# The eight attention heads of a hybrid decoder block in the opposite order

### What is the reference?

```python
def reference(x, ...):                       # x: (4, 4096, 1024) float32, one layer
    h = rms_norm(x, norm_g)
    q, k, v, z_a, u, vb, z_b, g_a, g_b = split(h @ w_in)
    # branch A: 8 heads, each with two maps of dimension 64 and values of 128
    s = q.k * 64**-0.5 - slope[head] * distance        # causal; slope[head] = 2**-(head+1)
    p = softmax(s)
    o = (p[:, :, 0] - lam * p[:, :, 1]) @ v
    y_a = rms_norm(o, subln_g) * (1 - lam_init) * silu(z_a)
    # branch B: spatial gating over chunks of 128 positions
    y_b = spatial_gating(gelu(u), gelu(vb), ln_b_g, ln_b_b, w_s, b_s) * silu(z_b)
    merged = sigmoid(g_a) * (y_a @ w_a) + sigmoid(g_b) * (y_b @ w_b)
    return rms_norm(x + merged @ w_out, final_g)
```

### What does the change do?

The list that gives the order of the heads is reversed. Every head keeps its window, its pieces and its steps; the plan of `quanta_of`, which goes by position in the list, follows the new order, and so do the weights' loads, which fetch the two heads of a pair together.

```diff
 NPROJ = 20
-HEADS = [7, 6, 5, 4, 3, 2, 1, 0]
+HEADS = [0, 1, 2, 3, 4, 5, 6, 7]
```

### What did one profiled run look like?

One profiled execution on the slowest core, in us unless ns is written; L12 is line 12 of the kernel. 1 busy time (PEld: TensorE's weight loads), 2 busy tenths in 40 slices (PEclk: granted clock), 3 DMA queues, 4 the chain that ended last, 5 costly groups with the idle time before them and its releaser, 6 DMA issues.

```text
span 1558.7 us, 27682 instructions; the slowest of 8 cores (1535.3 to 1558.7 us)
## 1 busy us (share of the span) xinstructions
PE 1261.8 (81%) x9909; PEld 710.2 (46%) x10020; DVE 566.2 (36%) x1019; ACT 772.1 (50%) x1331; POOL 139.9 (9%) x200
## 2 busy tenths in 40 slices
PE   2448999998998998988886359872599999999874
PEld 1326565565574564645554124431344544444321
DVE  4823323224224324243444435017522312233444
ACT  5712777777777777766556413960133411111222
POOL 0010001102001010011112200000000000000000
PEclk9999999999999999999997579995699999999988
DMA  7870000003000020000000092240124204403144
GB/s 206 239 81 13 1 2 2 1 2 42 1 2 1 1 39 5 2 2 1 2 1 2 13 138 28 28 54 1 41 27 55 28 1 54 55 3 52 68 177 161
DMA packets 61892, 63.60 MB, mean 41 GB/s; under 512 B 2496, under 2 KB 53056, under 8 KB 61760
## 3 DMA queue, kind: packets, MB, share of 16 engines
q0 software_dynamic: 52224, 33.56, 14.2%
q1 hardware_dynamic: 9536, 28.26, 6.4%
HBM read 78.59 MB, written 8.39 MB: 56 GB/s over the span
## 4 chain that ended last, share of the span: by engine, by line
PE 62%; DVE 12%; DMA 8%; issue 7%; ACT 6%; POOL 3%; another core or an unknown queue 1%; DVEq 0%; ACTq 0%; SPq 0%; POOLq 0%
PE psall L542 14%; PE psall L472 10%; PE psall L520 8%; PE psall L478 8%; PE psall L609 7%; PE psall L602 7%; PE psall L494 6%; ACT sb_P L666 4%; DMA sb_xt<-x 3%; POOL sb_P L424 2%; DVE sb_V L808 2%; DMA sb_tC<-x 2%; DVE sb_KT L805 2%; DMA sb_wh<-w_in 1%; DMA out<-sb_tC 1%
## 5 line engine op out<-in xcount | busy, mean ns | idle before, releaser
L666 ACT ACTIVATE sb_P<-psall,sb_bias 128x256 bf16<-128x256 f32 (+4 forms) x850 | 522.6, 663 | 215.4 <-PE psall L494 210.9
L520 PE MATMUL psall<-sb_V,sb_P 128*128 128x130 bf16 x3192 | 281.9, 223 | 42.4 <-POOL sb_P L424 27.1
L520 PEld LDWEIGHTS psall<-sb_V,sb_P 128*128 128x128 bf16 x3192 | 213.1, 99 | 118.0 <-issue 65.3
L542 PE MATMUL psall<-sb_wh,sb_hT_own 128*128 128x512 bf16 x1001 | 222.8, 383 | 6.1 <-DMA sb_wh<-w_in 3.0
L494 PE MATMUL psall<-sb_QT,sb_KT 64*128 64x512 bf16 (+3 forms) x1060 | 182.2, 341 | 1.2 <-DVE sb_V L808 0.9
L542 PEld LDWEIGHTS psall<-sb_wh,sb_hT_own 128*128 128x128 bf16 x1024 | 100.7, 99 | 127.2 <-issue 9.0
L424 POOL TENSOR_TENSOR sb_P<-sb_P,sb_trim 128x256 bf16<-128x256 bf16 x128 | 88.2, 689 | 692.3 <-ACT sb_P L666 692.3
L718 ACT ACTIVATE sb_tA<-psall 128x512 bf16<-128x512 f32 x64 | 38.2, 597 | 178.7 <-PE psall L609 178.7
L609 PE MATMUL psall<-sb_hT_own,sb_wh 128*128 128x512 bf16 x503 | 120.0, 379 | 0.5
L705 ACT ACTIVATE sb_tA<-psall 128x512 bf16<-128x512 f32 x64 | 38.1, 597 | 142.5 <-PE psall L542 142.5
L808 DVE CAST sb_V<-psall 128x512 bf16<-128x512 f32 x64 | 44.3, 692 | 175.7 <-PE psall L478 175.7
(11 more groups left out here) (119 smaller groups left out, 1146.0 us busy)
## 6 DMA issues: line engine op xcount, KB each, us to landing
sb_xt<-x SPq DMA_DIRECT2D x32, 512.0 KB, 5.6
sb_wh<-w_in POOLq DMA_DIRECT2D x24, 512.0 KB, 8.8
sb_tC<-x SPq DMA_DIRECT2D x16, 512.0 KB, 3.6
out<-sb_tC POOLq DMA_DIRECT2D x16, 512.0 KB, 3.0
sb_wK<-w_in POOLq DMA_DIRECT2D x4, 512.0 KB, 9.8
sb_wQ<-w_in POOLq DMA_DIRECT2D x4, 512.0 KB, 11.4
sb_wV<-w_in POOLq DMA_DIRECT2D x4, 512.0 KB, 13.9
sb_wh<-w_a POOLq DMA_DIRECT2D x4, 512.0 KB, 6.5
```

The costliest lines, as they stand in the source:

```text
L520: mm = e.matmul(reg, lhsT=P[n % NP][:, m, i * 128:(i + 1) * 128], rhs=V[p % 2][:, bi, :], start=fresh[ob], stop=False, skip_group_check=True)
L542: mm = e.matmul(bank(b), lhsT=hT_own[:, dc, s * 128:(s + 1) * 128], rhs=WB[wi][:, dc, :], start=(dc == 0), stop=(dc == 7))
L666: ex = e.activation(out=P[n % NP][:, :, a:b], in_=S[:, :, a:b], func=AF.Exp, scale=0.125, bias=bias[:, col:col + 1])
```

### What were the times without the change?

| | us |
|---|---|
| median of 3 runs (lowest to highest) | 1558.1 (1557.89 to 1649.06) |
| profiled execution: time; span of its slowest core | 1560.27; 1558.7 |
| spans of the 8 cores | 1535.3 to 1558.7 |
| TensorE matmuls busy | 1261.8 (81%) |
| ScalarE busy | 772.1 (50%), of it 522.6 the exponentials of L666 |
| VectorE busy | 566.2 (36%) |
| GpSimd busy | 139.9 (9%) |

### Did it help?

The edit cost 0.64% of the run time.

With the heads in the reverse order the kernel takes 1569.19 us (1567.89 us the lowest) against 1559.34 us: the ratio is 1.0064, 95% interval 1.0041 to 1.0086. It became some 10 us slower, not 4 us faster. Each time is the median of four executions, one of them on either side in a slower state of the chip (1724.19 us after, 1649.06 before); the ratio is that of the other three.

A forecast was written before the change was run, and what follows sets the result against it. Head 7 was taken as bound by TensorE with its projection, by ScalarE without: about 21 us saved there, 17 us added in head 0, net -4 us, so 1555 us, between 1544 and 1576.

The forecast's parts named there:

- only the last head counts: Attention: only heads 0 and 7 change; heads 1 to 6 carry a projection either way and keep their times.
- The term of head 0: Head 0, now with a projection: 15 + 34.6 us of TensorE work plus 17 of waits, 67 us; 17 us added.
- The term of head 7: Head 7, now without a projection: ScalarE's 81 us become the bound, 87 us with waits; about 21 us saved.
- the way to the other side: Head 7: TensorE falls to half clock, 64 us become some 128, kernel 1595 us; chance of over 2% slower 0.08.
- short dips of a few us in cost: Head 7: short dips of the clock, held likelier than a lasting half clock, would cost a few us.

### Why was the prediction wrong?

**The main cause.** Only the last head runs without the next head's projection. Reversing the list made head 0 carry one (49.8 to 65.7 us, 15.9 more) and freed head 7 (108.7 to 99.9 us, 8.8 less); with 2 us more in heads 1 to 3 the attention grew by 9.2 us, and the kernel by 10 (ratio 1.0064). The light head was the better one to leave alone, because the heavy head gives back little when its projection is taken away.

**That only the last head counts was right.** The prediction kept the times of heads 1 to 6, and they moved by under 1 us each. With the heads in the order 3, 2, 1, 0, 5, 4, 6, 7, heavy head last but light head in fourth place, the ratio to the kernel before was 1.0067. With only the last two heads of the old order exchanged, head 0 took 68.6 us, head 1, now alone, 53.9 instead of 72.5, and the ratio was 0.9996.

**The term of head 0 came out right, its parts less so.** The prediction added the projection's 34.6 us to head 0's own 15 us of TensorE work, 49.6 in all, and took 17 us of waits from head 1: 67 us. It measured 65.7, on the slowest core with 53.6 us of TensorE work and 12.4 us without in a stretch of 66, the clock at 0.97. The work was 4 us more and the waits 5 us less than forecast; that the two nearly cancelled was luck.

**The term of head 7 failed.** The prediction took ScalarE's 81 us as the new bound, with 6 us of waits, and said 87. It measured 99.9, of which ScalarE worked 77.7 to 79.9 by core. The step that failed was to put nearly all of ScalarE's 27 us of idle time in the old head 7 (108.6 - 81.2) down to the projection. Most of these waits stayed: ScalarE waited 26.5 us for scores in this head before and 23.6 us after. The head has 80 steps, 32 of them at the diagonal, where a block is masked. In 36 full steps the waits went with the projection: these steps went from 49.8 to 42.3 us together, which is most of the saving. Another 43, at and right behind the diagonal, went from 58.2 to 55.8. There the waits are a chain: exponential, mask on GpSimd, product with V, and behind it, in TensorE's order, the score matmuls that the next exponential needs. One turn of it in the trace: at the end of a group of queries TensorE waits 1.09 us for the last mask, and ScalarE then 1.45 us for scores. Two things kept these steps long, the masks and the clock. With the masks of head 7 left out it took 91.0 us, 8.9 less, part of that through the clock; with the clock held full and the masks in place it took 95.4, and the 43 steps 51.6, so that part of their waits did belong to the projection and was lost again to the clock. Full clock and no mask together would be 88.7 us by an estimate from the cores of the run without masks (89.6 us with 3.4 us at half clock, 92.4 with 13.7), close to the 87 that was forecast. Of the 12.9 us that were missing (99.9 - 87), the clock's share is then 4.5, that of the masks some 6.7 (95.4 - 88.7), and 1.7 are other waits. No run shows the 88.7 itself: without masks and with 18 us of idle matmuls that held the clock the head took 94.0 us, since part of these stood in front of work that was ready. The 11 us of the estimate that stay above ScalarE's work (77.9 in that run) are put down to shorter waits of the same order, such as 0.23 us after every second exponential, some 4 us over the 36 full steps; what they would cost with another order of TensorE's work was not tried.

**The clock, named as the way to the other side, was sized rightly and left out of the sum.** The prediction held a lasting half clock in head 7 (1595 us) unlikely, and short dips of a few us in cost likelier, but the 87 us had nothing for them. The clock was at half for 22 to 32 us of head 7, on the slowest core each time behind the diagonal steps of a group, and came back while TensorE worked through the next full steps (0.66, then 1.00 in neighbouring stretches). The Trainium skill, page "TensorE: Matmul & The Clock Gate", section "What's actually happening", says that "the default state is throttled, and activity releases the throttle"; for the release the trace agrees (that 0.66, then 1.00). With a few matmuls of no use placed where TensorE waits for the mask the clock stayed full on most cores and head 7 took 95.4 us, so the dips cost about 4.5 us. They explain a third of what was missing from the saving (12.9 us), not the rest. The Trainium skill's section "HAM oscillation — how this bites in real kernels", on the same page, shows falls of the clock behind long waits for a DMA; here no wait of TensorE in head 7 was longer than 1.1 us, and the clock fell all the same.

**A mean of the clock would have misled.** The old order left the light head at half clock for 44 us of its 49.8, the new one head 7 for 22 to 32 us of 99.9, and the mean granted clock of a core rose from 0.938 to 0.944 (the median of a die) while the kernel became slower. What the half clock cost the light head was not tried.

### What carries over to other kernels?

When filler work is taken out of a stage, what the stage gives back is not its length less the next engine's busy time. Sort that engine's idle time by kind of step: only the waits that stand behind the filler go, and those in a chain of dependences (here exponential, mask, product, next scores) stay. And where one item of a pipeline must run without filler, choose the one whose length with filler less its length without is greatest, and not by its weight. Here that was 16 to 19 us for the lightest head, by its place in the order, 19 for the second and 9 for the heaviest, so the two lightest were worth the same as last head (ratio 0.9996); the five between were not tried last.

### What was not expected of the hardware?

The clock fell to half right behind a stretch in which TensorE was busy for 6.8 us of 10 and never waited longer than 1.1 us. Eight idle matmuls in a group of queries (seven in the first), placed inside the waits for the mask, kept it full on five cores of eight for the whole head. ScalarE's exponentials of 1.11 us overlap when they stand back to back, two in 2.12 us, so that the busy time of the same 92 exponentials was 80.5 us in the old head 7 and 77.7 to 79.9, by core, in the new one.
